# The causal mask of diagonal attention blocks: on the scores by matmul, or on the probabilities by VectorE

### Which function is being tuned?

```python
def forgetting_attention(q, k, v, logf):
    F = jnp.cumsum(logf, axis=1).transpose(0, 2, 1)  # (B,H,S)
    scale = FOX_HEAD_DIM ** -0.5
    ...
        s = jnp.einsum('bqhd,bkhd->bhqk', q[:, q0:kend], k[:, :kend]).astype(jnp.float32) * scale
        s = s + F[:, :, q0:kend, None] - F[:, :, None, :kend]
        mask = (q0 + jnp.arange(Q_BLOCK))[:, None] >= jnp.arange(kend)[None, :]
        s = jnp.where(mask, s, NEG)
        p = jax.nn.softmax(s, axis=-1).astype(v.dtype)
        outs.append(jnp.einsum('bhqk,bkhd->bqhd', p, v[:, :kend]))
```

### What was edited?

The two mask matmuls of each diagonal block (identity times a tile of 0 and -30000, added to the scores in PSUM) go. In their place one VectorE instruction for both heads multiplies the first 128 columns of each head's probabilities, in place in `pb`, by a 0/1 triangle that the kernel already holds (`umat`), after bounding them at 3.0e38, so that an infinite exponential times 0 is 0. The step "mask" of block i - 1 stands in beat i, behind the pieces of that beat and ahead of the values of block i - 2. The values of a diagonal block wait for the mask in place of the exponential. The constant tile and its copy go too.

```diff
@@ def attention
             for _ in range(min(flow.left(), -(-flow.left() // left) + wait)):
                 flow.piece()
+            if 1 <= i <= len(blocks):
+                step("mask", l, *blocks[i - 1])
             if i >= 2:
                 hc, Qi, kj = blocks[i - 2]
@@ TensorE, "score"
-                if diag:
-                    e.wait_ge(s.const, 0)
                 for hi in range(2):
                     m = mm(ps[:, b + hi, 0:n], lhsT=kT[hc][hi][0:70, kj * 128:kj * 128 + 128], rhs=qT[hc][hi][0:70, c0:c0 + n],
-                           start=True, stop=not diag)
-                    if diag:
-                        m = mm(ps[:, b + hi, 0:128], lhsT=ident_bf[:, :], rhs=negmask_bf[:, :], start=False, stop=True)
+                           start=True, stop=True)
                 m.then_inc(s.score.sem, s.score.up((l, hc, Qi, kj)))
@@ TensorE, "value"
-                e.wait_ge(s.prob, (l, hc, Qi, kj))
+                if kj >= 4 * Qi:
+                    e.wait_ge(s.masked, (l, hc, Qi, kj))
+                else:
+                    e.wait_ge(s.prob, (l, hc, Qi, kj))
@@ VectorE
+            elif k == "mask" and st[4] >= 4 * st[3]:
+                u = st[1:]
+                v = pb[pbr.got[u][0]][:, :, 0:128]
+                e.wait_ge(s.const, 0)
+                e.wait_ge(s.prob, u)
+                stt(out=v, in0=v, scalar=3.0e38, in1=umat[:, :].unsqueeze(1).broadcast_to([128, 2, 128]), op0=ALU.min,
+                    op1=ALU.mult).then_inc(s.masked.sem, s.masked.up(u))
```

More of the change, by code:

```diff
@@ L22 @@
 NV = VPL * DEPTH + 8
-C_ID, C_U, C_INV, C_NEG, NCST = 0, 128, 256, 288, 416
+C_ID, C_U, C_INV, NCST = 0, 128, 256, 288
 NWS = 7
@@ L62 @@
     matmul = activation = tensor_tensor = scalar_tensor_tensor = tensor_scalar = nothing
-    tensor_copy = reciprocal = memset = dma_start = tensor_tensor_scan = then_inc = nothing
+    tensor_copy = reciprocal = memset = affine_select = dma_start = tensor_tensor_scan = then_inc = nothing
 class Ring:
@@ L113, in __init__ @@
         self.x, self.xpn, self.hid = s("x"), s("xpn"), s("hid")
+        self.masked = s("masked")
         self.ginit, self.gsum, self.gpool = s("ginit"), s("gsum"), s("gpool")
@@ L211, in build @@
     ident_bf = new("ident_bf", [128, 128], BF16)
-    negmask_bf = new("negmask_bf", [128, 128], BF16)
     cinv = new("cinv", [128, 32], F32)
@@ L912, in tensor_program @@
                 n0 = max(0, kj - 4 * Qi) * 128
-                n, c0, diag = TT - n0, Qi * TT + n0, kj >= 4 * Qi
+                n, c0 = TT - n0, Qi * TT + n0
                 e.wait_ge(s.qdone, (l, hc, Qi))
@@ L1272, in vector_program @@
                 copy(ident_bf[:, :], ctmp[:, C_ID:C_ID + 128])
-                copy(negmask_bf[:, :], ctmp[:, C_NEG:C_NEG + 128])
                 copy(cinv[:, :], ctmp[:, C_INV:C_INV + 32])
@@ L1700, in host_consts @@
                 (1.0 / np.minimum(t + 1, w)).astype(np.float32)[None, :]
-    cst[:, C_NEG:C_NEG + 128] = np.where(k[:, None] > k[None, :], -30000.0, 0.0).astype(np.float32)
     return cst
```

### What does the profiler show before the change?

One profiled execution on the slowest core, in us unless ns is written; L12 is line 12 of the kernel. 1 busy time (PEld: TensorE's weight loads), 2 busy tenths in 40 slices (PEclk: granted clock), 3 DMA queues, 4 the chain that ended last, 5 costly groups with the idle time before them and its releaser, 6 DMA issues.

```text
span 2482.2 us, 39405 instructions; the slowest of 8 cores (2470.6 to 2482.2 us)
## 1 busy us (share of the span) xinstructions
PE 2327.3 (94%) x13976; PEld 1158.9 (47%) x13976; DVE 1174.0 (47%) x1863; ACT 939.9 (38%) x1422; POOL 261.3 (11%) x282
## 2 busy tenths in 40 slices
PE   5898899999988999999998889999998999999998
PEld 2465564444433444444445546544443344444444
DVE  4545454444445534343564544544443464443346
ACT  4576572223433302111336757422243431203023
POOL 3200210001100001000021012000110000100000
PEclk9788999999999999999999999999999999999999
DMA  8400375324610237322422005733364004653003
GB/s 182 71 2 11 35 82 127 40 35 60 97 14 1 26 43 88 40 30 47 90 65 36 10 2 67 148 34 35 43 89 72 1 1 51 66 62 35 1 15 122
DMA packets 168893, 128.95 MB, mean 52 GB/s; under 512 B 6272, under 2 KB 141824, under 8 KB 168704
## 3 DMA queue, kind: packets, MB, share of 16 engines
q0 software_dynamic: 139680, 80.92, 28.6%
q1 hardware_dynamic: 29024, 45.51, 6.3%
HBM read 190.14 MB, written 16.78 MB: 83 GB/s over the span
## 4 chain that ended last, share of the span: by engine, by line
PE 81%; DVE 6%; ACT 5%; issue 4%; POOL 1%; DMA 1%; DVEq 0%; ACTq 0%; SPq 0%; POOLq 0%
PE ps L1098 18%; PE ps L1086 17%; PE ps L1009 13%; PE ps L1018 4%; PE ps L921 4%; PE ps L1026 4%; PE ps L1073 4%; PE ps L891 3%; PE ps L1054 3%; PE ps L938 2%; ACT T L1123 2%; PE ps L896 1%; PE ps L879 1%; PE ps L971 1%; ACT pb L1172 1%
## 5 line engine op out<-in xcount | busy, mean ns | idle before, releaser
L1086 PE MATMUL ps<-A,wsl 128*128 128x512 bf16 x1792 | 392.9, 379 | 0.0
L1009 PE MATMUL ps<-A,wsl 128*128 128x512 bf16 x1536 | 343.5, 380 | 0.0
L1250 ACT ACTIVATE T<-ps 128x512 f32<-128x512 f32 x192 | 114.7, 597 | 597.2 <-PE ps L1086 596.3
L1098 PE MATMUL ps<-hid,wsl 128*128 128x512 bf16 x1536 | 332.5, 379 | 0.0
L1172 ACT ACTIVATE pb<-ps 128x1024 bf16<-128x1024 f32 (+1 forms) x320 | 282.0, 895 | 126.4 <-PE ps L921 82.1
L1476 DVE TENSOR_TENSOR x<-ps,x 128x512 f32<-128x512 f32 (+2 forms) x272 | 179.1, 660 | 233.3 <-PE ps L1098 233.2
L1086 PEld LDWEIGHTS ps<-A,wsl 128*128 128x128 bf16 x1792 | 175.2, 98 | 209.5 <-issue 0.3
L1009 PEld LDWEIGHTS ps<-A,wsl 128*128 128x128 bf16 x1536 | 150.7, 98 | 181.9 <-issue 1.9
L1470 DVE TENSOR_TENSOR hid<-T 128x512 bf16<-128x512 f32 x192 | 132.9, 692 | 216.3 <-ACT T L1250 216.3
L1098 PEld LDWEIGHTS ps<-hid,wsl 128*128 128x128 bf16 x1536 | 150.3, 98 | 181.2
L1437 DVE SCALAR_TENSOR_TENSOR T<-T,ps 128x512 f32<-128x512 f32 x128 | 85.2, 686 | 220.2 <-PE ps L1018 220.2
(11 more groups left out here) (154 smaller groups left out, 2690.3 us busy)
## 6 DMA issues: line engine op xcount, KB each, us to landing
wsl<-w_ff POOLq DMA_DIRECT2D x52, 512.0 KB, 7.5
x<-xT SPq DMA_DIRECT2D x64, 256.0 KB, 10.4
wsl<-w_in POOLq DMA_DIRECT2D x30, 512.0 KB, 9.2
wsl<-w_xkv POOLq DMA_DIRECT2D x16, 512.0 KB, 7.2
xsave<-x SPq DMA_DIRECT2D x32, 256.0 KB, 3.8
x<-xsave SPq DMA_DIRECT2D x32, 256.0 KB, 9.5
wsq<-w_qkv POOLq DMA_DIRECT2D x24, 256.0 KB, 8.2
wcr<-w_ff POOLq DMA_DIRECT2D x12, 512.0 KB, 15.2
```

Of the source, the lines that this page charges most:

```text
L1009: m = mm(ps[:, b, :], lhsT=w[:, dc, j % 2 * 128:j % 2 * 128 + 128], rhs=A[:, dc, cols(t)], start=dc == 0, stop=dc == 7)
L1086: m = mm(ps[:, b, :], lhsT=w[:, dc, jj * 128:jj * 128 + 128], rhs=A[:, dc, cols(t)], start=dc == 0, stop=dc == 7)
L1098: m = mm(ps[:, b, 0:tw], lhsT=w[:, kc, j % 2 * 128:j % 2 * 128 + 128], rhs=hid[:, kc, t * TT + c0:t * TT + c0 + tw], start=kc == 0, stop=k ...
```

### How long did it take before?

| | |
|---|---|
| time before, median of 3 runs | 2638.85 us (2476.68 to 2768.84) |
| the profiled execution | 2483.77 us |
| its span on the slowest core | 2482.2 us (cores: 2470.6 to 2482.2) |
| TensorE matmul busy | 2327.3 us, 94% |
| VectorE busy | 1174.0 us, 47% |
| ScalarE busy | 939.9 us, 38% |
| chain that ended last | TensorE 81%, VectorE 6%, ScalarE 5%, issue 4% |

### Faster or slower?

New time over old: 1.0192, so slower.

The kernel became slower. The ratio of after to before is 1.0192, with a 95% interval from 1.0147 to 1.0238, so it is slower, by about 2%; whether by more than 2% stays open. The median of all timed runs went from 2559.72 us (2476.68 to 2768.84, 4 runs) to 2621.25 us (2524.59 to 2742.52, 4 runs).

What follows compares the result with a forecast made beforehand. The prediction took TensorE to set the pace in the attention stages for most of the time. It summed 17 - 4 - 4 = 9 us off 2483.77, so about 2475 us, 8 times in 10 between 2456 and 2496 us.

Steps and rivals of the forecast that it cites:

- 17 - 4 = 13 us: Attention stages: 17 us gained from 256 removed mask matmuls, less 4 us where TensorE already waits for the exponential.
- the term for the wait: Values behind the mask: some 0.5 us between exponential and values, mostly covered by projection pieces; 4 us lost for other beats.
- the gain of 17 us from the removed matmuls: TensorE in the attention stages: 256 mask matmuls fewer save 16 to 18 us if TensorE never waited.
- The price of 0.06 us a matmul: TensorE: a mask matmul moves the next matmul's start by about 0.06 us; nearer 0.1 us at a lower clock.
- TensorE sets the pace: Two attention stages: TensorE bounds most of the time, busy 89.93 and 90.76 us of two 100 us stretches.
- The 4 us taken off for waits on the exponential: Runs of diagonal blocks without projection work: TensorE already waits for the exponential, so 4 us of the gain is idle time.
- The mask's price: VectorE: one mask operation over 128 x 256 elements costs about 0.42 us, from a similar operation's 423 ns.
- VectorE had room for the sum: VectorE: 128 mask operations add 54 us, which a half idle engine can hold.
- a way to the other side: All 128 diagonal blocks: values wait 0.42 us and the clock falls; 54 us against 17 gained; slower by over 2%: 0.06.

### Why was the prediction wrong?

The prediction was 2475 us, 9 us faster than the profiled execution before; measured were 2524.59 and 2528.01 us, some 48 us slower than before.

The main cause is where the mask stands in VectorE's queue. The value matmuls of a diagonal block now wait for an operation that VectorE, working in order, reaches only after the other work of that round of the attention loop (a beat): the lagged work (norm outputs, gelu and pooling steps, which the plan runs a beat or more behind the piece they belong to), and VectorE's part of the beat's own pieces, mostly evictions. TensorE waited 58.6 us for masks, 50 times for 128 blocks. With the same mask moved ahead of all that, and nothing else changed, the kernel took 2490 to 2496 us and those waits were 17.9 us: 33 of the 48 us are the place. With the mask between the two it took 2515 us, with waits of 38.3 us: lagged work and pieces have each about half of it.

The Trainium skill, "TensorE: Matmul & The Clock Gate", section "Architectural detail: the array is 16× 32×32, not 1× 128×128", says that ScalarE and VectorE take their queues strictly first in, first out. The trace agrees: masks whose last exponential was done at 117.71 us started at 120.70, right behind eight norm operations and two evictions.

The place costs in two ways. Between the mask ahead of the beat's work and the changed kernel the two attention stages grew by 35 us, of which 15 were idle time of TensorE; the other 20 went into the same matmuls at a lower granted clock (0.93 and 0.89 in the two stages, in place of 0.94 and 0.94; 16 and 19 us by the medians of the eight cores).

In the prediction's own terms: taking the matmuls away was to bring 17 - 4 = 13 us, and the kernel with no mask on either engine was 9 us slower than before. The mask operation was to cost 4 us; over that kernel it costs 6 us ahead of the beat's work and 39 us where the change put it. (The split goes by this order: in the changed kernel itself the matmuls are worth nothing either way.) Point by point:

- The step that failed first is the term for the wait: "Most beats have a projection piece to cover it; for the others I take 4 us back." The wait was sized by the mask's own delay, some 0.5 us, and the queue ahead of it, though named, got no number. A piece covers about a microsecond (four projection matmuls took 1.03 us); what stood ahead of one mask took 4.6 us (3.25 us of norm, 1.38 us of evictions), and some of it waits for ScalarE first. The waits were 58.6 us, not 4.
- The second is the gain of 17 us from the removed matmuls. With all masking left out, on both engines, the kernel took 2487 us, 9 us more than before. The price of 0.06 us a matmul is borne out roughly: per attention stage, busy time times granted clock fell by 8.4 and 8.9 us for 128 matmuls. But the granted clock of these stages went from 0.96 and 0.97 to 0.92, so that TensorE stayed busy for as long as before (230.30 and 230.17 us, against 229.44 and 227.46, on the same core), and its idle time rose by some 3 us a stage. Where the clock stayed at 0.95, on one core in the first stage, the stage was shorter: 262.1 us in place of 266.8. Putting the 256 matmuls back into the changed kernel gave 2523.4 and 2531.1 us, no slower than without them.
- That TensorE sets the pace was read from a stretch in which it was busy for 89.93 of 100 us. That core was granted a clock of 0.82 there; six of the eight cores were busy for 81.6 to 83.3 us. The 4 us taken off for waits on the exponential had no working either; before, TensorE waited 7.1 us for it ahead of scores.
- The mask's price was right (419 ns, from a neighbour's 423), and VectorE had room for the sum: 48 us more busy time, still 48% of the span. But room on average is no promise for its queue. The same operation with nobody waiting for its result, beside the old mask matmuls, took 2495.87 and 2496.72 us, 18 us more than before, and 2519.07 in a third run, in which four cores had a lower clock: the query tile's end, which VectorE makes as well, came later, and TensorE's waits for it on one core went from 37.9 to 47.9 us.
- The length of the operation is a smaller part: cut to one column per head, 161 ns, the kernel took 2514 us, 12 us less than with the full mask, and the values still waited 48.6 us.
- The prediction named a way to the other side, at about 2520 us: the values wait for VectorE in every diagonal block, and the clock falls in the gaps. It is near the way that it went, and the chance given to more than 2% was 0.06; the measured ratio is 1.0192, with an interval up to 1.0238. That its time came so close is in part luck: its wait was 0.42 us in all of 128 blocks, 54 us, and it still counted a gain of 17 us; the waits came from the queue, 50 of them, and there was no gain.

Behind one of these waits the lower clock can be seen. In the changed kernel TensorE ran at 1.00 of its upper level, 2.4 GHz, was busy for 1.10 of 4.20 us up to 121.2 us while it waited for a mask, and over the next 2.80 us had a mean of 0.57, most of it at the lower level, 1.2 GHz.

The Trainium skill, "TensorE: Matmul & The Clock Gate", section "HAM oscillation — how this bites in real kernels", describes matmul bursts that start at the half rate after each wait for data. The trace agrees in this place, with the 0.57 behind the 3.16 us gap; there a DMA was waited for, here another engine.

What stays open: why the clock is lower once the mask matmuls are gone. With no mask on either engine it is so in both stages, with the mask on VectorE in the second alone (0.89, and 0.95 with the matmuls put back); what in TensorE's activity decides it was not isolated.

### What carries over to other kernels?

Work that moves to a half idle engine is priced by its place in that engine's queue: list what stands ahead of it in the same beat, with durations, and compare that with the slack of the consumer. If a consumer on the bounding engine waits for it, issue it ahead of whatever can be late; here the order alone was worth 33 us, more than half of it through the clock behind the waits. And work taken off TensorE in a stage with gaps may bring nothing if the granted clock falls: look at the stage's clock before and after, on all cores, not at the count of matmuls alone.

### What did the runs show of the hardware?

- With 128 of 2494 matmuls taken out of an attention stage, its mean granted clock was 0.92 in place of 0.96 and 0.97, and TensorE was busy for as long as before (medians of the eight cores: 0.92 and 0.92, in place of 0.955 and 0.965).
- With the same matmuls and longer waits between them, TensorE's busy time in the two attention stages was 477 us in place of 456, at mean clocks of 0.93 and 0.89 in place of 0.94.
- A scalar-tensor-tensor of 128x256 elements with both inputs in bf16 took 419 ns, as long as one with f32 inputs (423 ns). The two differ in more than the type (the second also sums its output), so what the narrower type brings by itself is not shown.
